# Decode attention in plain f32 on 32-column groups

**Trace summary.** How to read it: one execution, slowest core, us unless ns; L and a number is a source line. 1 busy time by engine, 2 the same in 40 slices (tenths; PEclk the granted TensorE clock), 3 DMA queues, 4 the chain that set the end, 5 groups by cost and what they waited for, 6 DMA issues and landing times.

```text
span 3441.0 us, 49665 instructions
## 1 busy us (share of the span) xinstructions
PE 2972.1 (86%) x17970; PEld 2775.7 (81%) x17970; DVE 1332.7 (39%) x2005; ACT 994.2 (29%) x1549; POOL 971.2 (28%) x436
## 2 busy tenths in 40 slices
PE   5535336999999999989999999899898999999998
PEld 4535335889999999979997777778797999999997
DVE  6999996421111111251113555555334111111114
ACT  4323225232111111221113544455423211111113
POOL 2757571222212121231110000055613122222221
PEclk9767667999999999999996999988789999999998
DMA  3000000111111111122411201377511111111111
GB/s 95 19 24 12 24 12 20 43 37 40 52 40 46 43 43 49 37 68 82 121 39 31 70 25 25 101 254 262 195 43 37 40 46 43 40 52 34 52 36 70
DMA packets 243747, 206.54 MB, mean 60 GB/s; under 512 B 18252, under 2 KB 218956, under 8 KB 243652
## 3 DMA queue, kind: packets, MB, share of 16 engines
q1 hardware_dynamic: 230535, 186.66, 17.8%
q10 hardware_dynamic: 13133, 18.80, 1.6%
HBM read 183.16 MB, written 23.13 MB: 60 GB/s over the span
## 4 chain that ended last, share of the span: by engine, by line
PE 72%; DVE 15%; issue 7%; ACT 3%; DMA 1%; POOL 1%; DVEq 0%; ACTq 0%; SPq 0%; POOLq 0%
PE PS L706 19%; PE PS L708 18%; PE PS L707 18%; DVE yacc L1644 8%; PE PS L964 4%; PE PS L990 3%; PE PS L948 2%; DVE tm L1506 2%; PE PS L1027 1%; DVE rs L1485 1%; PE PS L1068 1%; PE PS L1040 1%; PE PS L1069 1%; PE PS L1041 1%; ACT pr L1394 1%
## 5 line engine op out<-in xcount | busy, mean ns | idle before, releaser
L706 PE MATMUL PS<-xhi,whi 128*128 128x352 f32 x3456 | 1144.4, 331 | 269.0 <-DVE u L1608 188.3
L708 PE MATMUL PS<-xlo,whi 128*128 128x352 f32 x3456 | 1122.3, 325 | 0.0
L707 PE MATMUL PS<-xhi,wlo 128*128 128x352 f32 x3456 | 1121.0, 324 | 0.0
L622 POOL TENSOR_TENSOR wlo<-wraw,whi 128x1024 fp32r<-128x1024 f32 x208 | 510.7, 2456 | 1608.4 <-ACT whi L1136 1608.4
L706 PEld LDWEIGHTS PS<-xhi,whi 128*128 128x128 f32 x3456 | 657.5, 190 | 311.6 <-DVE u L1608 190.3
L707 PEld LDWEIGHTS PS<-xhi,wlo 128*128 128x128 f32 x3456 | 660.9, 191 | 0.0
L708 PEld LDWEIGHTS PS<-xlo,whi 128*128 128x128 f32 x3456 | 658.6, 191 | 0.0
L1543 DVE TENSOR_TENSOR ht<-PS,ht 128x352 f32<-128x352 f32 x132 | 69.1, 525 | 908.4 <-PE PS L708 904.4
L1136 ACT ACTIVATE whi<-wraw 128x1024 fp32r<-128x1024 f32 x208 | 218.8, 1052 | 595.2 <-PE PS L708 567.2
L706 PE MATMUL PS<-hhi,whi 128*128 128x352 f32 x1056 | 341.2, 323 | 8.8 <-issue 8.8
L707 PE MATMUL PS<-hhi,wlo 128*128 128x352 f32 x1056 | 338.5, 321 | 0.0
(11 more groups left out here) (197 smaller groups left out, 3036.5 us busy)
## 6 DMA issues: line engine op xcount, KB each, us to landing
wraw<-in_ffn_w_gu SPq DMA_DIRECT2D x88, 512.0 KB, 3.8
kr<-in_cache_k SPq DMA_DIRECT2D x64, 512.0 KB, 4.8
vr<-in_cache_v SPq DMA_DIRECT2D x64, 512.0 KB, 4.8
wraw<-in_ffn_w_down SPq DMA_DIRECT2D x32, 384.0 KB, 3.4
wraw<-in_attn_w_in SPq DMA_DIRECT2D x24, 512.0 KB, 3.9
wraw<-in_ffn_w_down SPq DMA_DIRECT2D x32, 320.0 KB, 3.1
wraw<-in_conv_w_in SPq DMA_DIRECT2D x16, 512.0 KB, 3.8
wraw<-in_conv_w_out SPq DMA_DIRECT2D x8, 512.0 KB, 4.0
```

The costliest lines, as they stand in the source:

```text
L622: nc.gpsimd.tensor_tensor(wlo[:, s, :], wraw[:, s, :], whi[:, s, :].bitcast(F32), ALU.subtract).then_inc(w_lo, 1)
L706: nc.tensor.matmul(out, wh, hi[:, k, blk(b)], start=(k == 0), stop=False)
L707: nc.tensor.matmul(out, wl, hi[:, k, blk(b)], start=False, stop=False)
L708: m = nc.tensor.matmul(out, wh, lo[:, k, blk(b)], start=False, stop=(k == kc - 1))
```

**Old kernel.**

| what | value |
|---|---|
| median of 3 executions | 3474.57 us (3445.11 to 3509.44) |
| the profiled execution: its span | 3441.0 us |
| TensorE matmul busy | 2972.1 us (86%) |
| VectorE, ScalarE, GpSimd busy | 1332.7, 994.2, 971.2 us |
| data rate in the slices 27 to 29 of 40 (decode) | 254, 262, 195 GB/s |
| loads of key and value pages | 64 + 64, 512 KB each, 4.8 us from issue to landing |

**Reference program.**

```python
def fox_sample(q, k, v, logf, cache_k, cache_v, cache_logf, page_table):
    DB, T, H, dh = q.shape
    scale = dh ** -0.5
    P = page_table.shape[1] * cache_k.shape[1]
    kp = cache_k[page_table].reshape(DB, P, H, dh).astype(k.dtype)
    vp = cache_v[page_table].reshape(DB, P, H, dh).astype(v.dtype)
    lp = cache_logf[page_table].reshape(DB, P, H).astype(jnp.float32)
    k_all = jnp.concatenate([kp, k], axis=1)
    v_all = jnp.concatenate([vp, v], axis=1)
    c = jnp.cumsum(jnp.concatenate([lp, logf], axis=1), axis=1)
    cT = jnp.transpose(c, (0, 2, 1))
    s = jnp.einsum('bqhd,bkhd->bhqk', q, k_all, preferred_element_type=jnp.float32) * scale
    s = s + cT[:, :, P:, None] - cT[:, :, None, :]
    kpos = jnp.arange(P + T)
    qpos = P + jnp.arange(T)
    s = jnp.where(kpos[None, :] <= qpos[:, None], s, -jnp.inf)
    pr = jax.nn.softmax(s, axis=-1)
    o = jnp.einsum('bhqk,bkhd->bqhd', pr.astype(v.dtype), v_all)
    return o.reshape(DB, T, H * dh)
```

**Patch.** Keys and values are no longer split: their copies are f32. The eight chunks of 128 features hold two heads each. The queries of one chunk are a stationary block of 32 columns (8 in use), and chunk c goes to the column group c % 4 of the array and to the half c // 4 of the result. The value product of a chunk is made the same way, over its own 128 features alone, so that the selection of a head's output is one of position, after two transposes. Evictions of transposed keys alternate between ScalarE and VectorE. The sums of forget values are loaded with eight transfers for a request, at another page of the loop; the mask is transposed by 64 small matmuls; buffers are cleared by GpSimd. The diff, cut to its core (long runs of removed lines stand in the listing above):

```diff
...
+        KT = at("KT", [P, 2, C, PAST // 2], F32, H0)
+        assert after("KT") <= where["kr"][0]
+        vr = at("vr", [P, 4, D], F32, where["xhi"][0])
+        cbx = at("cbx", [P, 2, PAST], F32, after("vr"))
+        PTs = at("PTs", [P, NPG, C, 32], F32, after("cbx"))
+        PTn = at("PTn", [NS, C, 32], F32, after("PTs"))
+        assert after("PTn") <= where["xlo"][0]
+        NMT = at("NMT", [P, 2, NREQ, NS], F32, where["fz"][0])
+        S = at("S", [P, 2, PAST + NS], F32, where["rs"][0])
+        assert after("S") <= where["tm"][0]
+        ob = at("ob", [P, 2, P], F32, where["negct"][0])
...
-                past(sp, v_lo, b * NPG + (j - 3))
+                past(sp, v_mm, b * NPG + (j - 3))
                 v = page(b * NPG + j)
-                sp.dma_start(raw_values(j), cache_v[0][ds(v, 1)].rearrange("a p h d -> p (a h d)")
+                sp.dma_start(vr[:, j % 4, :], cache_v[0][ds(v, 1)].rearrange("a p h d -> p (a h d)")
                              ).then_inc(v_ld[j % 4], 16)
...
-                past(sp, d_s, (b - 1) * 4 + 1)
-                sp.dma_start(cbx[:, :],
-                             cb_scr[ds(b * H, H), :].rearrange("h (a k) -> h a k", a=1).broadcast_to([H, TNEW, PAST])
-                             ).then_inc(cb_ld, 16)
+                past(sp, d_s, (b - 1) * 4 + 3)
+                for j in range(4):
+                    for g in range(2):
+                        rows = cb_scr[ds(b * H + (8 * g + 2 * j), 2), :].rearrange("h (a k) -> h a k", a=1)
+                        sp.dma_start(cbx[32 * j:32 * j + 8, g, :], rows.broadcast_to([2, TNEW, PAST])
+                                     ).then_inc(cb_ld, 16)
...
+            pool.wait_ge(f_hi, 1)
+            nc.gpsimd.memset(qx[:, :, :], 0.0).then_inc(d_z, 1)
+            pool.wait_ge(a_pv, NTILES)
+            nc.gpsimd.memset(cbx[:, :, :], 0.0).then_inc(d_z, 1)
+            nc.gpsimd.memset(PTs[:, :, :, :], 0.0).then_inc(d_z, 1)
+            nc.gpsimd.memset(PTn[:, :, :], 0.0).then_inc(d_z, 1)
...
-                m = nc.tensor.transpose(PS[0:H * TNEW, 0, b * NS:(b + 1) * NS],
-                                        NM[:, b, :, :].rearrange("p h t -> p (h t)"), ident[0:NS, 0:NS])
+                for c in range(C):
+                    j, g = c % 4, c // 4
+                    n = (g * NREQ + b) * NS
+                    m = nc.tensor.matmul(PS[32 * j:32 * j + 8, 0, n:n + NS],
+                                         NM[:, b, 2 * c:2 * c + 2, :].rearrange("p h t -> p (h t)"),
+                                         ident[0:NS, 0:NS], start=True, stop=True)
...
             def page_tr(b, j):
-                n = b * NPG + j
                 pe.wait_ge(k_ld[j % 4], b * 32 + (16 * (j // 4) + 16))
-                past(pe, k_lo, n - 1)
-                if j == 1:
-                    past(pe, d_s, b * 4)
+                past(pe, k_act if j % 2 == 0 else k_dve, b * 4 + j // 2)
                 for c in range(C):
                     m = nc.tensor.transpose(PS[:, 2 * (j % 2) + c // 4, (c % 4) * P:(c % 4 + 1) * P],
                                             kr[:, j % 4, c * P:(c + 1) * P], ident[:, :])
                 m.then_inc(k_tr, 1)
-            def scores(b, g):
-                pe.wait_ge(k_lo, b * NPG + (2 * g + 2))
-                if g == 0:
+            def scores(b, half):
+                pe.wait_ge(k_act, b * 4 + (2 * half + 2))
+                pe.wait_ge(k_dve, b * 4 + (2 * half + 2))
+                if half == 0:
                     pe.wait_ge(d_q, b * 2 + 2)
-                    past(pe, d_s, b * 4)
-                out = PS[:, 4 + g // 2, (g % 2) * 2 * P:(g % 2 + 1) * 2 * P]
+                    past(pe, pt_ev, b * 5)
+                else:
+                    pe.wait_ge(d_s, b * 4 + 1)
                 for c in range(C):
-                    nc.tensor.matmul(out, qs[:, c, :], KTh[:, g % 2, c, :], start=(c == 0), stop=False)
-                    m = nc.tensor.matmul(out, qs[:, c, :], KTl[:, g % 2, c, :], start=False, stop=(c == C - 1))
+                    j, g = c % 4, c // 4
+                    m = nc.tensor.matmul(PS[32 * j:32 * j + 32, 4 + g, :], qx[:, c, :], KT[:, half, c, :],
+                                         start=True, stop=True)
                 m.then_inc(k_sc, 1)
             def new_scores(b):
                 for c in range(C):
-                    m = nc.tensor.matmul(PS[0:H * TNEW, 3, 0:NS], qx[:, c, :, :].rearrange("p h t -> p (h t)"),
-                                         newqk[:, C + c, :], start=(c == 0), stop=(c == C - 1))
+                    j, g = c % 4, c // 4
+                    m = nc.tensor.matmul(PS[32 * j:32 * j + 32, 6, g * NS:(g + 1) * NS], qx[:, c, :],
+                                         newqk[:, C + c, :], start=True, stop=True)
                 m.then_inc(k_sc, 1)
...
+            def exp_tr(b, part):
+                for n in ((0, 1, 2), (3, 4))[part]:
+                    if n == 0:
+                        pe.wait_ge(s_exp, b * 2 + 2)
+                        past(pe, d_s, b * 4 + 4)
+                    if n >= 3:
+                        pe.wait_ge(pt_ev, b * 5 + (n - 2))
+                    for i in range(4 if n < 4 else 2):
+                        g = n // 2 if n < 4 else i
+                        if n < 4:
+                            k = 4 * (n % 2) + i
+                            m = nc.tensor.transpose(PS[:, 4 + n % 3, i * P:(i + 1) * P],
+                                                    S[:, g, k * P:(k + 1) * P], ident[:, :])
+                        else:
+                            m = nc.tensor.transpose(PS[0:NS, 5, i * P:(i + 1) * P], S[:, g, PAST:PAST + NS],
+                                                    ident[:, :])
+                    m.then_inc(pt_tr, 1)
+            def values_page(b, k):
+                if k == 0:
+                    pe.wait_ge(pt_ev, b * 5 + 5)
+                    past(pe, d_ob, b)
+                pe.wait_ge(v_ld[k % 4], b * 32 + (16 * (k // 4) + 16))
+                for c in range(C):
+                    j, g = c % 4, c // 4
+                    m = nc.tensor.matmul(PS[32 * j:32 * j + 32, 7, g * P:(g + 1) * P], PTs[:, k, c, :],
+                                         vr[:, k % 4, c * P:(c + 1) * P], start=(k == 0 and g == 0), stop=False,
+                                         skip_group_check=True)
                 m.then_inc(v_mm, 1)
-                if j == NPG - 1:
-                    for f in range(2):
-                        m = nc.tensor.matmul(PS[:, 6 + f, :], PTn[:, :], vnew[:, 512 * f:512 * f + 512],
-                                             start=False, stop=True)
+                if k == NPG - 1:
+                    for c in range(C):
+                        j, g = c % 4, c // 4
+                        m = nc.tensor.matmul(PS[32 * j:32 * j + 32, 7, g * P:(g + 1) * P], PTn[:, c, :],
+                                             vnew[:, c * P:(c + 1) * P], start=False, stop=(g == 1),
+                                             skip_group_check=True)
                     m.then_inc(p_pv, 1)
             def select(b):
                 pe.wait_ge(d_ob, b + 1)
-                for c in range(C):
-                    m = nc.tensor.matmul(PS[:, 6, c * 8:c * 8 + 8], ob[:, c * P:(c + 1) * P],
-                                         isum[:, c * 8:c * 8 + 8], start=True, stop=True)
+                for g in range(2):
+                    m = nc.tensor.transpose(PS[:, 6, g * P:(g + 1) * P], ob[:, g, :], ident[:, :])
                 m.then_inc(o_sel, 1)
             def request(b, values, selects):
                 for j in range(NPG):
                     page_tr(b, j)
                     if j == 0 and selects:
+                        pe.wait_ge(d_s, b * 4)
                         select(b - 2)
...
+                    if values and j in (1, 2):
+                        if j == 1 and selects:
+                            pe.wait_ge(d_o, b * 2 - 2)
+                        exp_tr(b - 1, j - 1)
+                    if j == 5:
+                        scores(b, 0)
+                    if j == 6:
+                        if values:
+                            pe.wait_ge(pt_ev, b * 5)
+                        new_scores(b)
+                    if j >= 3 and values:
+                        values_page(b - 1, j - 3)
+                scores(b, 1)
                 if values:
-                    values_page(b - 1, NPG - 2)
-                    values_page(b - 1, NPG - 1)
+                    for k in (5, 6, 7):
...
-            def key_hi(b, j):
+            def key_out(b, j):
                 act.wait_ge(k_tr, b * NPG + (j + 1))
...
+                past(act, k_sc, b * 3 - (2 if j < 4 else 0))
+                nc.scalar.activation(KT[:, j // 4, :, (j % 4) * P:(j % 4 + 1) * P],
+                                     banks(0, D).rearrange("p (c f) -> p c f", f=P), ACT.Copy).then_inc(k_act, 1)
+            def sample_probs_out(b, ns):
+                for n in ns:
```

(213 more changed lines are left out.)

**Predicted.** TensorE was taken to set the decode stage's pace. Period -14 us, tail about -12, clearing +4 and mask matmuls +6 summed to -16; the forecast was 3455 us, range 3400 to 3540.

**Outcome.** New time over old: 1.0183, so slower.

The changed kernel took 3518.44 us (median of 19 executions, 3497.36 to 3573.69), the kernel before 3474.57 us (median of 19, 3427.45 to 3509.44). The ratio of the two is 1.0183, with a 95% interval of 1.0152 to 1.0213: slower by 1.8%, some 63 us. The ratio goes by the executions of each kernel that lie within 1.5% of its fastest one; the medians over all executions are 44 us apart. The profiled execution has a span of 3516.5 us against 3441.0.

What follows compares the result with a forecast made beforehand.

Steps and rivals of the forecast that it cites:

- the sum: Whole kernel: period 7 x -2 = -14 us, tail about -12, buffer clearing +4, mask matmuls +6, together -16 us.
- no period under 25 us: Decode transfers: 8.6 MB a request stay, DMA engines 0.83 busy at 289 GB/s, which leaves no period under 25 us.
- the 31: Decode loop: period of one request expected at 31 us, against 33.1 before; counted as 7 x -2 = -14 us.
- Overlap of the column groups: Decode scores and values: about two passes at once, near 7 us each instead of 13.8, what the split costs now.
- The strongest way to the other side: Decode products: column groups do not overlap, period 42 us and time about 3535 us; slower by over 2% had chance 0.18.
- The softmax chain: Decode, before the probability transposes: new wait of about 6 us for sums, a maximum (2 x 1.25 us) and two exponentials.
- the rival: Posed when reordering loads, not in the forecast: forget sums, 6.6 us of SyncE's queue, hold loads up; reordering gains at most 10 us.
- Tail, mask and clearing: Outside the period: tail without V's split about -12 us, clearing of buffers +4, the 64 small mask matmuls +6.

**Why the prediction was wrong.**

**Main cause.** The kernel got slower, by 1.8%, because loads of keys stand behind loads of values in one queue, and the change made the latter wait for TensorE's own value products. Before, GpSimd's split released a slot of the value buffer, which holds four pages, ahead of the product; without a split, only the product releases it. The key pages behind it in the queue wait with it, though their own slots are free (one of them for 15 us), and TensorE then waits for the keys: 97.8 us in the decode stage, 1.9 before. The queue itself waited 117.8 us for value products. The period of the decode loop, one for each request, went from 33.1 to 44.4 us. With the same loads in another order, free keys ahead of waiting values, and nothing else changed, the period was 29.5 us and the time 3404.67 us, 0.9896 of the kernel before; by the ratios that is about 99 us less than the changed kernel. With the wait for the product alone put into the kernel before, TensorE's waits for keys rose from 1.9 to 14.6 us, its period by 2.3 us and the time to 1.0143 of it (1.0073 to 1.0213), some 49 us of which the loop shows 16. So the wait alone makes TensorE wait for keys, in a smaller size; why the size is 11.3 us a period in the changed kernel is not shown.

**The direction and the sum.** I forecast 3455 us, a small gain (the sum gave 16 us, which is 3459); the time was 3518.44, inside the range of 3400 to 3540 but on the other side of the kernel before. The step that failed is the period: I put it at 31 us, from TensorE's work and the softmax chain. I bounded the loads by their rate alone ("no period under 25 us") and never followed the order in which they are issued. The bound by rate was right and beside the point: the changed kernel moved 201 GB/s in a stretch of 50 us where the kernel before had moved 289. With the order mended the period is 29.5, so the 31 would have been a fair figure for everything but the queue, though with some luck: its terms were off by several us, as follows.

**Overlap of the column groups.** The stationary blocks of eight chunks go to four column groups in turn, and I expected about two passes at once, since both passes of a chunk go to one group, and so about 7 us for the scores of a request and 7 for its values. The groups overlap almost fully. Sixteen passes of 512 columns took 1.92 us at full clock, and 7.03 us with all of them on one group: 3.7 at once. For a value page it was 0.64 against 1.93 us. At full clock the scores of a request so cost 3.8 us and the values 5.1; in the changed kernel, where part ran at the lower clock, 5.5 and 5.6. The two terms together were too high by 5 us a request at full clock, and by 3 as it ran. This did not cause the loss. It is worth its time even beside the waits: with all passes on one group the products of a request were busy for some 21 us more, and the period grew by 15.8.

**The strongest way to the other side.** I named missing overlap, at 3535 us. The time did come out near that number, for another reason. With overlap really taken away the kernel took 3660.15 us, in one execution.

**The softmax chain.** I named a new wait of about 6 us for sums, maximum and exponentials before the probability transposes. The length was right: in the period that ends its scores at 2380 us the chain took 6.1 us, from 2379.95 to 2386.03, with 2.35 us for the maximum and 1.17 each for the two exponentials. As a wait it was wrong, since TensorE had value products and key transposes to do until 2385.27. It then stood idle for 1.9 us, but what ended that was VectorE's copy of the output of an earlier request, and the exponentials had ended 0.8 us after it fell idle. Only the first request waited for them longer, 4.3 us.

**The forget sums.** Eight transfers in place of one hold the queue for 6.6 us a request. They were the rival. Issued by GpSimd instead, one wait of about 5 us went out of each period, but the period only fell to 43.2 us and the time to 1.0155 of the kernel before, no clear gain over 1.0183.

**Tail, mask and clearing.** The tail gave 5.9 us where I had 12. From the start of the mask matmuls to the first prompt scores it was 4.35 us, 4.07 before, where I had added 6. Clearing the buffers at the start of the decode stage took 3.8 us of GpSimd, near the 4 that I had counted, but TensorE stood idle for only 2.3 of them.

**The rest of the difference.** The profiled run also spent about 12 us more in the prompt attention (391.2 us against 379.3), which the change does not touch: the granted clock was 0.50 from 1826 to 1902 us, 0.62 before. In the other runs of this study it was between 0.50 and 0.87 there. The changed kernel with its loads in another order had 0.63 and again 379.3 us, so this is scatter and no effect of the change.

**What to carry to other kernels.**

When a change removes a step between a load and its consumer, look at what that step released: the buffer now comes free later, and every transfer behind it in the same queue is later too. A bound on transfers needs both the rate and the order: write the queue in the order in which its slots come free, and put no load whose slot is free behind one that waits for the slowest engine. A wait on TensorE can cost more than itself: here, after waits of 4 to 5 us, the eight transposes and the value page that followed ran at a granted clock of 0.50 and took 3.0 us in place of 1.7.

**What the runs showed of the hardware.**

- Column groups of 32 overlap across consecutive f32 matmuls even where the two passes of one matmul go to the same group: 3.7 at once for 512 columns and 3.0 for 128. The Trainium skill, "TensorEngine Tiling (Array Packing)", section Key Properties, says that different tiles can execute in parallel, and its section Theoretical Speedup gives up to 4 times for a dimension of 32 or less; this case's runs agree, with 1.92 against 7.03 us, 3.7 times.
- 128 mask matmul instructions (8 columns of weights, 32 moving ones, over four column groups) took 1.24 us together, about 10 ns each, where I had counted 6 us.
- After a wait of 4 to 5 us for a load, eight transposes took 1.97 us and not 1.09, and value products 1.08 and not 0.64; the granted clock was 0.50. Taking one wait of about 5 us away gave back only 1.2 us a period: idle time fell by 3.2, and the same work took 2.1 more at a mean granted clock of 0.74 against 0.80.
- A load of 512 KB stood 1.24 us after the one before it where the queue did not wait; the eight of 32 KB of a request's forget sums held the queue for 6.6 us together, 0.8 each.
